# 24 of 56 projection tiles computed in half chunks inside the stick-breaking and delta stages, three PSUM banks a head, mixed heads through DRAM

## The chip, the core and the metric

The kernel runs on one core of a Trainium2 chip. TensorE multiplies into PSUM (8 banks of 512 float32 columns), VectorE, ScalarE and GpSimd work on tiles of 128 partitions, SyncE issues most DMAs. Each engine works off its instructions strictly in the order in which they are written; only semaphores tie them together. The metric is the time of one execution on the device in microseconds, median of several runs.

## The reference

One decoder layer for 512 tokens of width 2048, all in float32:

```python
h = rms_norm(x, norm1_w)
proj = h @ w_in                       # 7168 columns + 16 for the gates
sb_q, sb_k, sb_v = ...                # 8 stick-breaking heads of 128
z = einsum('bhqd,bhkd->bhqk', qb, kf) * scale
log_1mb = where(causal, log_sigmoid(-z), 0.0)
after = cumsum(log_1mb, axis=3, reverse=True) - log_1mb
weights = where(causal, exp(log_sigmoid(z) + after), 0.0)     # @ v
qkv = silu(causal_depthwise_conv(proj[..., GQ, GK, GV], conv_w))
# 8 gated delta heads: l2-normalised q, k; chunkwise triangular inverse, then
# v_new = u_i - w_i @ state;  o = (q_i * exp(gc_i)) @ state + attn_i @ v_new
# state = state * exp(g_last) + k_dec^T v_new
o_gdn = rms_norm(o_gdn, out_norm_w) * silu(gz)
x = x + concatenate([o_sb, o_gdn]) @ w_o
x = x + hierarchical_moe(rms_norm(x, norm2_w), ...)          # 32 experts, top 2
```

## The kernel before

Stages follow each other, with a barrier of all engines between them.

`project_stage`: the activations lie transposed in SBUF as a high and a low part (`hT_hi`, `hT_lo`, 8 MB together), and the output is made transposed, as tiles of 128 features by 512 tokens. 56 tiles in 14 groups of four, a group in four chunks of 4 x 128 rows of `w_in`. A chunk is a DMA of 1 MB to `w_raw` (L270), a rounded copy `w_hi` on ScalarE (L289), the rest `w_lo` on VectorE (L324) and 48 matmuls on TensorE (L347 to L349). Finished groups go from PSUM to `p_stage` (L298) and to `proj_scratch` in DRAM (L314). Tiles 0 to 23 are q, k, v of the stick heads, 24 to 47 q, k, v of the delta heads, 48 to 55 the gate z.

`stick_stage`: four pairs of heads (u = 0, 1), four PSUM banks a head. SyncE loads q, k, v of a pair (`s_qkv`, L415). TensorE makes four logit blocks a head (L536, L539), VectorE and ScalarE the softplus (`s_lg`, `s_spl`), TensorE the cumulated sums (L545, L548), ScalarE the weights (`s_wgt`, L449), TensorE the output (L559), and ScalarE and VectorE leave it as `mix_hi` and `mix_lo` in SBUF. The squares of the next pair (L424), their sums (L519) and inverse roots (L428, L431) are laid in between.

`delta_stage`: four pairs again. A start-up loads `d_raw` and all z tiles, convolves pair 0 (L849, L852), makes gates and level masks. A pair has a head (row matmuls L1022, L1023; differences `d_dt` L902; unit keys `d_kn` L909; products kk and kq L1030, L1031; transposes; first X and Y), six levels of the triangular inverse (L1059, then L1065 and L1067, with ScalarE copying `d_P`, VectorE updating X and Y and doing five convolution steps of the next pair, GpSimd having made the masked blocks of all levels ahead, L714), and a scan over four chunks of 128 tokens (L1074 to L1095) with the sums for the next pair in between. The end is a sum of squares (L1101), its inverse root (L823, L826), the gate (L983), the cast to `mix_hi` (L829) and GpSimd's `mix_lo` (L727).

`out_proj_stage` multiplies the mixed heads with `w_o`; then come routing and the experts, whose weights stream in by DMA.

What sets the order around the change is only how the program is written: each engine's block is a list of steps, with loops over pairs.

## Time and profile before

| | us |
|---|---|
| median of three runs (2494.57 to 2495.84) | 2494.99 |
| the profiled execution | 2492.84 |
| its span, first to last instruction | 2491.0 |
| TensorE busy | 2021.8 (81%) |
| VectorE, ScalarE, GpSimd busy | 579.0, 472.3, 207.9 |

The profile is one execution; matmul durations in it overlap (each is drawn to its end, while the next has begun), so the spacing of starts tells what a stream of them takes. The sum of the prediction is made against the span.

### The profile page before, as it was taken

What the parts mean: (1) busy time and instruction counts of PE and PEld (TensorE: products, weight loads), DVE (VectorE), ACT (ScalarE), POOL (GpSimd) and SP (SyncE); (2) the same over time, 40 slices, a digit from 0 to 9 for tenths busy, and PEclk for the clock granted to TensorE, in tenths of its full rate; (3) what the DMA queues carried; (4) which work ended last, traced back from release to release, by engine and by line L of the source; (5) the groups of instructions that cost most, each with busy time, mean ns of one, the idle gap of its engine ahead of it and who ended that gap; (6) DMA issues with size and microseconds to landing.
All of it is one profiled execution on the core that took longest, in us unless ns stands there. A gap on an engine that the chain in (4) does not pass through costs nothing. (4 is left out here: it accounts for less than half of the span.)

```text
span 2491.0 us, 24739 instructions
## 1 busy us (share of the span) xinstructions
PE 2021.8 (81%) x9406; PEld 1273.6 (51%) x9406; DVE 579.0 (23%) x953; ACT 472.3 (19%) x633; POOL 207.9 (8%) x185
## 2 busy tenths in 40 slices
PE   6999999999886688776998578777777777877874
PEld 5888888888554467656876433222222222222221
DVE  4221222122154755752221400000000000000000
ACT  4222222212254443332111210000000000000000
POOL 0000000000000522440000000000000000000000
PEclk8999999999998688888999679999999999989998
DMA  5333333432112000002420959999999999999994
GB/s 203 118 121 118 121 122 110 135 118 84 42 55 84 23 26 25 0 0 103 151 84 15 420 240 397 416 413 412 410 412 409 398 395 397 390 387 403 412 412 157
DMA packets 120908, 544.25 MB, mean 218 GB/s; under 512 B 19651, under 2 KB 19750, under 8 KB 67366
## 3 DMA queue, kind: packets, MB, share of 16 engines
q1 hardware_dynamic: 109046, 503.85, 51.7%
q0 software_dynamic: 11824, 39.88, 4.8%
q8 instruction: 25, 0.41, 0.1%
q14 instruction: 13, 0.11, 0.0%
HBM read 520.60 MB, written 56.62 MB: 232 GB/s over the span
## 5 line engine op out<-in xcount | busy, mean ns | idle before, releaser
L1669 PE MATMUL ps<-e_raw,x 128*64 128x512 f32 x2016 | 502.1, 650 | 175.3 <-DMA e_raw<-in_w 174.5
L1669 PEld LDWEIGHTS ps<-e_raw,x 128*64 128x64 f32 x2016 | 147.5, 149 | 517.0 <-issue 268.9
L347 PE MATMUL ps<-hT_hi,w_hi 128*128 128x512 f32 x896 | 349.9, 390 | 6.4 <-DVE w_lo L324 6.4
L348 PE MATMUL ps<-hT_lo,w_hi 128*128 128x512 f32 x896 | 349.5, 390 | 0.0
L349 PE MATMUL ps<-hT_hi,w_lo 128*128 128x512 f32 x896 | 349.5, 390 | 0.0
L1678 PE MATMUL ps<-e_raw,e_hT 128*64 128x512 f32 x1008 | 228.2, 597 | 36.5 <-DMA e_raw<-in_w 35.5
L324 DVE TENSOR_TENSOR w_lo<-w_raw,w_hi 128x2048 fp32r<-128x2048 f32 x56 | 128.3, 2292 | 471.6 <-ACT w_hi L289 471.6
L289 ACT ACTIVATE w_hi<-w_raw 128x2048 fp32r<-128x2048 f32 x56 | 107.2, 1916 | 468.5 <-PE ps L349 466.7
L347 PEld LDWEIGHTS ps<-hT_hi,w_hi 128*128 128x128 f32 x896 | 168.9, 189 | 41.5 <-DVE w_lo L324 6.5
L348 PEld LDWEIGHTS ps<-hT_lo,w_hi 128*128 128x128 f32 x896 | 168.9, 189 | 35.1
L349 PEld LDWEIGHTS ps<-hT_hi,w_lo 128*128 128x128 f32 x896 | 168.8, 188 | 35.2
L1678 PEld LDWEIGHTS ps<-e_raw,e_hT 128*64 128x64 f32 x1008 | 67.7, 136 | 185.5 <-issue 113.3
L1624 DVE TENSOR_TENSOR e_hid<-e_act,ps 128x512 f32<-128x512 f32 x16 | 11.0, 687 | 602.7 <-PE ps L1669 602.7
L1181 PE MATMUL ps<-o_hi,mix_hi 128*128 128x512 f32 x256 | 102.1, 399 | 22.3 <-DVE o_lo L1158 22.3
L1551 POOL DMA_INDIRECT out<-x,e_row_i x32 | 51.8, 1618 | 798.9 <-DVE x L1634 629.9
L1182 PE MATMUL ps<-o_hi,mix_lo 128*128 128x512 f32 x256 | 101.5, 397 | 0.0
L1183 PE MATMUL ps<-o_lo,mix_hi 128*128 128x512 f32 x256 | 101.3, 396 | 0.0
L1566 ACT COPY x<-ps 128x512 f32<-128x512 f32 x64 | 34.7, 588 | 334.5 <-PE ps L1653 334.5
L1059 PE MATMUL ps<-d_X,x 128*128 128x128 f32 x384 | 63.1, 324 | 38.2 <-DVE d_X L939 32.1
L1634 DVE TENSOR_SCALAR x<-ps,e_gate 128x1024 f32<-128x1024 f32 x16 | 20.5, 1283 | 265.6 <-PE ps L1678 265.6
L1059 PEld LDWEIGHTS ps<-d_X,x 128*128 128x128 f32 x384 | 57.1, 231 | 41.5 <-POOL x L714 24.8
L1576 ACT ACTIVATE e_act<-ps 128x512 f32<-128x512 f32 x16 | 9.6, 597 | 354.2 <-PE ps L1669 354.2
(292 smaller groups left out, 2044.6 us busy)
## 6 DMA issues: line engine op xcount, KB each, us to landing
e_raw<-in_w SPq DMA_DIRECT2D x378, 1024.0 KB, 20.5
w_raw<-in_w_in SPq DMA_DIRECT2D x56, 1024.0 KB, 5.1
o_raw<-in_w_o SPq DMA_DIRECT2D x16, 1024.0 KB, 5.1
proj_scratch<-p_stage POOLq DMA_DIRECT2D x14, 1024.0 KB, 8.9
s_qkv<-proj_scratch SPq DMA_DIRECT2D x8, 768.0 KB, 4.9
d_raw<-proj_scratch SPq DMA_DIRECT2D x8, 768.0 KB, 4.6
e_pre<-in_w SPq DMA_DIRECT2D x6, 1024.0 KB, 13.9
xs<-in_x SPq DMA_DIRECT2D x4, 1024.0 KB, 10.2
```

Source lines behind the costliest of these rows:

```text
L289: nc.scalar.activation(hi[:, ch % 2], raw[:, ch % RAW], ACT.Copy).then_inc(hi_done, 1)
L324: nc.vector.tensor_tensor(lo[:, ch % 2], raw[:, ch % RAW], hi[:, ch % 2].bitcast(F32), ALU.subtract).then_inc(lo_done, 1)
L347: nc.tensor.matmul(out, hi[:, ch % 2, k, w], hT_hi[:, kt, :], start=kt == 0, stop=False)
L348: nc.tensor.matmul(out, hi[:, ch % 2, k, w], hT_lo[:, kt, :], start=False, stop=False)
L349: mm = nc.tensor.matmul(out, lo[:, ch % 2, k, w], hT_hi[:, kt, :], start=False, stop=kt == KT - 1)
L1059: mm = nc.tensor.matmul(ps[:, 4 * u + 2, cols(c)], blk[u][:, l - 1, c, :], X[u][:, c, :], start=True, stop=True)
L1181: nc.tensor.matmul(out, mix_hi[:, kt, tok], hi[:, ch % 2, k], start=kt == 0, stop=False)
L1182: nc.tensor.matmul(out, mix_lo[:, kt, tok], hi[:, ch % 2, k], start=False, stop=False)
L1183: mm = nc.tensor.matmul(out, mix_hi[:, kt, tok], lo[:, ch % 2, k], start=False, stop=kt == KT - 1)
L1551: pool.indirect_dma_start(out=io.out, out_offset=bass.IndirectOffsetOnAxis(ap=row_i[u][:, 0:1], axis=0), in_=y, in_offset=None, bounds_che ...
L1669: mm = nc.tensor.matmul(ps[HALF[u], bank, :], xT[:, k, HALF[u]], w[:, u, j * FE:(j + 1) * FE], start=k == 0, stop=k == KT - 1)
L1678: mm = nc.tensor.matmul(ps[HALF[u], YB + c, :], hT[:, k, HALF[u]], w[:, u, c * FE:(c + 1) * FE], start=k == 0, stop=k == KC - 1)
```

## The change

The projection stage makes 32 tiles: q, k, v of the stick heads and the first four tiles each of delta q and k. The other 24 are 12 units of two tiles. A new class `Filler` holds their steps: load (0.5 MB, four buffers), split on ScalarE and VectorE, 24 matmuls into PSUM banks 6 and 7, copy to `f_stage`, store. The stick stage works off 32 half chunks, eight a pair, the start-up of the delta stage four, its pairs 0 to 2 four each, all in the head. The activations stay in SBUF through both stages. For banks 6 and 7 each head gives up one bank: logit blocks 1 and 3 share a bank, so steps in the delta head stand in another order (kq apart from kk). For the room in SBUF the masked blocks have two buffers in place of six and z is loaded pair by pair. The mixed heads are written to DRAM, and read into the place of the activations while the last delta pair runs; that pair's own go there directly.

```diff
-N_GRP = 14
+N_GRP = 8
+F_COLS = 2 * P
+F_RAW = 4
+F_BANK = 6
...
+class Filler:
...
+        self.units = [TILE_GV, TILE_GV + 2]
+        self.units += [kind + 2 * i for i in (2, 3) for kind in (TILE_GQ, TILE_GK, TILE_GV)]
+        self.units += [TILE_GZ + 2 * i for i in pairs]
+        self.chunks = 4 * len(self.units)
...
+    def load(self, sp, io, j):
+        if j >= self.chunks:
+            return
+        if j >= F_RAW:
+            sp.wait_ge(self.lo_done, j - F_RAW + 1)
+        col = self.units[j // 4] * P
+        sp.dma_start(self.raw[:, j % F_RAW], io.w_in_v[:, j % 4 * KC:(j % 4 + 1) * KC, col:col + F_COLS]).then_inc(
+            self.raw_in[j % F_RAW], 16)
+    def store(self, sp, io, unit):
+        sp.wait_ge(self.staged, unit + 1)
+        tile = self.units[unit]
+        sp.dma_start(io.proj[tile:tile + 2].rearrange("f p t -> p f t"), self.stage[:]).then_inc(self.stored, 16)
+    def split_hi(self, nc, act, turn, c, first=False):
+        act.wait_ge(self.raw_in[c % F_RAW], turn * 16 + 16)
+        if not first:
+            act.wait_ge(self.mm_done, turn * 4 + (c % 4 - 1))
+        nc.scalar.activation(self.hi[:, c % 2], self.raw[:, c % F_RAW], ACT.Copy).then_inc(self.hi_done, 1)
+    def split_lo(self, nc, dve, turn, c):
+        dve.wait_ge(self.hi_done, turn * 4 + (c % 4 + 1))
+        nc.vector.tensor_tensor(self.lo[:, c % 2], self.raw[:, c % F_RAW], self.hi[:, c % 2].bitcast(F32),
+                                ALU.subtract).then_inc(self.lo_done, 1)
+    def products(self, nc, pe, ps, turn, c, first=False):
+        c = c % 4
+        if c == 0 and not first:
+            pe.wait_ge(self.staged, turn)
+        pe.wait_ge(self.lo_done, turn * 4 + (c + 1))
+        for f in range(2):
+            out, w = ps[:, F_BANK + f, :], slice(f * P, (f + 1) * P)
+            for k in range(KC):
+                kt = c * KC + k
+                nc.tensor.matmul(out, self.hi[:, c % 2, k, w], self.hT_hi[:, kt, :], start=kt == 0, stop=False)
+                nc.tensor.matmul(out, self.hi[:, c % 2, k, w], self.hT_lo[:, kt, :], start=False, stop=False)
+                mm = nc.tensor.matmul(out, self.lo[:, c % 2, k, w], self.hT_hi[:, kt, :], start=False, stop=kt == KT - 1)
+        mm.then_inc(self.mm_done, 1)
+    def out(self, nc, act, ps, turn, first=False):
+        act.wait_ge(self.mm_done, turn * 4 + 4)
+        if not first:
+            act.wait_ge(self.stored, turn * 16)
+        nc.scalar.copy(self.stage[:], ps[:, F_BANK:F_BANK + 2, :]).then_inc(self.staged, 1)
...
+            sp.dma_start(ab_raw[:], io.w_in_v[:, :, IN_COLS - 2 * HEADS:IN_COLS]).then_inc(ab_in, 16)
+            with sp.Fori(1, PAIRS - 1) as pair:
+            for ch in range(BODY):
+                sp.wait_ge(lo_done, (PAIRS - 1) * BODY + (ch - RAW + 1))
+                load(ch, PAIRS - 1, LAST[ch // CH] * P).then_inc(raw_in[ch % RAW], 16)
+            for j in range(F_RAW):
+                fill.load(sp, io, j)
...
+        def tri_bank(u, kb):
+            first = {0: 0, 1: 0, 2: 0, 3: 3 * P}[kb]
+            return ps[:, 3 * u + {0: 1, 1: 0, 2: 2, 3: 0}[kb], first:first + T - kb * P]
...
+            def load_qkv(i):
+                for u in range(2):
+                    if i:
+                        sp.wait_ge(z_done[u], (i - 1) * NT + NT + AHEAD)
+                    sp.dma_start(qkv[u][:], io.proj_qkv[:, :, i * 2 + u:i * 2 + u + 1, :].rearrange(
+            load_qkv(0)
+            for i in range(PAIRS):
+                for c in range(8):
+                    fill.load(sp, io, i * 8 + c + F_RAW)
+                    if c == 1 and i:
+                        fill.store(sp, io, i * 2 - 1)
+                    if c == 2 and i + 1 < PAIRS:
+                        load_qkv(i + 1)
+                    if c == 5:
+                        fill.store(sp, io, i * 2)
+            fill.store(sp, io, PAIRS * 2 - 1)
...
+            def heads(i, first, more):
+                log_part(i, 0)
+                log_part(i, 1)
+                fill.split_hi(nc, act, i * 2, 1, first)
+                log_part(i, 2)
+                log_part(i, 3)
+                split(i, 2)
                 if more:
                     for u in range(2):
                         square(i + 1, u)
+                weights(i, 0)
+                weights(i, 1)
+                split(i, 3)
+                weights(i, 2)
+                split(i, 4)
+                fill.out(nc, act, ps, i * 2, first)
+                weights(i, 3)
+                split(i, 5)
+                if more:
                     for u in range(2):
                         rsqrt_sums(i + 1, u)
+                for u in range(2):
                     act.wait_ge(o_done[u], i + 1)
+                    if not first:
+                        act.wait_ge(mix_out[u], i * 32)
+                    nc.scalar.copy(m_hi[u][:], ps[:, 3 * u, :]).then_inc(mhi_done[u], 1)
+                for c in (6, 7, 8):
+                    split(i, c)
+                fill.out(nc, act, ps, i * 2 + 1)
...
+            def cumulate(i, n):
+                    if kb == 1:
+                        pe.wait_ge(w_done[u], i * NT + 1)
...
+            def heads(i, first, more):
+                logits(i, 0)
+                logits(i, 1)
+                products(i, 0, first)
+                logits(i, 2)
+                logits(i, 3)
+                products(i, 1)
+                cumulate(i, 0)
+                cumulate(i, 1)
+                products(i, 2)
+                cumulate(i, 2)
+                products(i, 3)
+                cumulate(i, 3)
+                products(i, 4)
...
+                products(i, 5)
+                if more:
+                    for u in range(2):
                         turn_v(i + 1, u)
+                products(i, 6)
+                products(i, 7)
...
+            def store_mix(i):
+                for done, tile, dst in (("mh_done", dt, io.mix_hi), ("ml_done", at, io.mix_lo)):
+                    for u in range(2):
+                        sp.wait_ge(m[done][u], i + 1)
+                        sp.dma_start(dst[HEADS + i * 2 + u].bitcast(F32), row(tile[u])).then_inc(m["mix_out"][u], 16)
...
+            for c in range(4):
+                fill.load(sp, io, UNIT * 4 + c + F_RAW)
+            fill.store(sp, io, UNIT)
+            for i in range(PAIRS):
+                load_z(i)
+                if i + 1 < PAIRS:
+                    load(i + 1)
+                    for c in range(4):
+                        fill.load(sp, io, (UNIT + i + 1) * 4 + c + F_RAW)
+                    fill.store(sp, io, UNIT + i + 1)
+                    store_mix(i)
...
+                        if l > 2:
+                            pool.wait_ge(m["P_mm"][u], i * NLV + (l - 2))
+                        pool.tensor_tensor(out=blk[u][(l - 1) % 2][:], in0=at[u][:],
...
+            def load_mix(first, count):
+                for tile, src in ((mix_hi, io.mix_hi), (mix_lo, io.mix_lo)):
+                    pool.dma_start(tile[:, first:first + count, :], src[first:first + count].rearrange(
+                        "e p t -> p e t")).then_inc(mix_in, 16)
...
+            pool.wait_ge(fill.mm_done, fill.chunks)
+            load_mix(0, HEADS)
+            for u in range(2):
+                pool.wait_ge(m["mix_out"][u], 32 * (PAIRS - 1) + AHEAD)
+            load_mix(HEADS, HEADS - 2)
...
+                    elif n == 5:
+                        if more:
+                            silu(i + 1, 1)
+                            square(i + 1, 1)
+                        for u in range(2):
+                            silu_z(i, u)
                         load_exp_and_ln(nc)
...
+                    if more and c % 2:
+                        for u in range(2):
+                            ln_sums(i + 1, u, c // 2, 3 * u + 2)
+                            if c == NT - 1:
+                                rsqrt_sums(i + 1, u)
...
-                for u in range(2):
-                    b = 4 * u
+                if more:
+                    fill.split_lo(nc, dve, i + (UNIT + 1), 1)
...
+                if more:
+                    fill.split_lo(nc, dve, i + (UNIT + 1), 2)
+                for u in range(2):
+                    dve.wait_ge(m["kq_done"][u], i + 1)
+                    nc.vector.tensor_tensor(qk[u][:], dt[u][:], chunks(ps[:, 3 * u, :]), ALU.mult).then_inc(m["qk_done"][u], 1)
...
+                if more:
+                    fill.split_lo(nc, dve, i + (UNIT + 1), 3)
...
+                    if ahead and n == 0:
+                        fill.split_lo(nc, dve, i + (UNIT + 2), 0)
...
+                    sum_squares(0, u, n, 3 * u + 1 + n, True)
+            fill.products(nc, pe, ps, UNIT, 2)
+            fill.products(nc, pe, ps, UNIT, 3)
...
+                    pe.wait_ge(m["rows_done"][u], i * 2 + 1)
+                    nc.tensor.matmul(ps[:, 3 * u, :], s.ones[:], row(row_g[u]), start=True,
+                                     stop=True).then_inc(m["row_mm"][u], 1)
+                if more:
+                    products(i, 0)
+                for u in range(2):
+                    pe.wait_ge(m["on_done"][u], i + AHEAD)
                     pe.wait_ge(m["rows_done"][u], i * 2 + 2)
+                if more:
+                    products(i, 1)
...
+                        mm = nc.tensor.matmul(ps[:, 3 * u, cols(c)], kn[u][:, cols(c)], qn[u][:, cols(c)], start=True, stop=True)
+                    mm.then_inc(m["kq_done"][u], 1)
```

ScalarE in the stick stage, from the last logarithms of a pair to its last weights. Before (`s_sq` are the squares for the next pair, `s_wgt` the weights):

```order
L437 ACTIVATE s_lg<-s_lg 128x512 x2
L441 ACTIVATE s_lg<-s_lg,one 128x512 x2
L423 ISA
L424 ACTIVATE s_sq<-s_qkv 128x1024 x2
L449 ACTIVATE s_wgt<-ps 128x128 x2
L449 ACTIVATE s_wgt<-ps 128x256 x2
L449 ACTIVATE s_wgt<-ps 128x384 x2
L449 ACTIVATE s_wgt<-ps 128x512 x2
```

After; `f_hi` is the split of a half chunk, `f_stage` the copy of a finished unit:

```order
L558 ACTIVATE s_lg<-s_lg 128x512 x2
L562 ACTIVATE s_lg<-s_lg,one 128x512 x2
L163 ACTIVATE f_hi<-f_raw 128x1024
L542 ACTIVATE s_sq<-s_qkv 128x1024 x2
L569 ACTIVATE s_wgt<-ps 128x128 x2
L569 ACTIVATE s_wgt<-ps 128x256 x2
L163 ACTIVATE f_hi<-f_raw 128x1024
L569 ACTIVATE s_wgt<-ps 128x384 x2
L163 ACTIVATE f_hi<-f_raw 128x1024
L188 COPY f_stage<-ps 128x1024
L569 ACTIVATE s_wgt<-ps 128x512 x2
L163 ACTIVATE f_hi<-f_raw 128x1024
```

The squares kept their place in front of the first weights; five steps of the filler stand between the others.

SyncE's DMAs in the stick stage, after, from its first row to the fifth half chunk's store, with what each waits for (`f_lo` the low part of a half chunk, `lo_done` and `z_done1` the logits of head 0 and 1, the first under an older semaphore's name; before, this queue held only the `s_qkv` loads):

```order
L511 DMA s_qkv<-proj_scratch 128x3x512 x2
L150 DMA f_raw<-in_w_in 128x4x256 [waits f_lo] x3
L511 DMA s_qkv<-proj_scratch 128x3x512 [waits lo_done]
L511 DMA s_qkv<-proj_scratch 128x3x512 [waits z_done1]
L150 DMA f_raw<-in_w_in 128x4x256 [waits f_lo] x3
L156 DMA proj_scratch<-f_stage 128x2x512 [waits f_staged]
L150 DMA f_raw<-in_w_in 128x4x256 [waits f_lo] x4
```

The loads of the second pair's `s_qkv` stand behind the third weight load of the stage, which waits for a low part (`f_lo`).

VectorE in the head of a delta pair, from the first product of `d_at` (decay times row) to the first Y. Before:

```order
L917 TENSOR_TENSOR d_at<-d_dt,ps 128x512
L921 TENSOR_TENSOR d_at<-d_at,ps 128x512
L922 TENSOR_TENSOR d_qk<-d_dt,ps 128x512
L917 TENSOR_TENSOR d_at<-d_dt,ps 128x512
L921 TENSOR_TENSOR d_at<-d_at,ps 128x512
L922 TENSOR_TENSOR d_qk<-d_dt,ps 128x512
L925 SCALAR_TENSOR_TENSOR d_Y<-d_at,lvl 128x512 x2
L930 TENSOR_TENSOR d_Y<-d_Y,ident 128x512 x2
```

After, from the first low part (`f_lo`) to the third:

```order
L167 TENSOR_TENSOR f_lo<-f_raw,f_hi 128x1024
L1160 TENSOR_TENSOR d_at<-d_dt,ps 128x512
L1163 TENSOR_TENSOR d_at<-d_at,ps 128x512
L1160 TENSOR_TENSOR d_at<-d_dt,ps 128x512
L1163 TENSOR_TENSOR d_at<-d_at,ps 128x512
L166 REGISTER_ALU
L167 TENSOR_TENSOR f_lo<-f_raw,f_hi 128x1024
L1168 TENSOR_TENSOR d_qk<-d_dt,ps 128x512 x2
L1171 SCALAR_TENSOR_TENSOR d_Y<-d_at,lvl 128x512 x2
L1176 TENSOR_TENSOR d_Y<-d_Y,ident 128x512 x2
L166 REGISTER_ALU
L167 TENSOR_TENSOR f_lo<-f_raw,f_hi 128x1024
```

Three low parts (`f_lo`) stand in the row now, and the two kq products (`d_qk`) moved behind both heads' `d_at`.

## Rows read from the trace of the kernel before

**Rows 1.** the page's head: length and number of instructions

```profile
span 2491.0 us, 24739 instructions
```

**Rows 2.** stretches by stage; columns in the first row, clock as share

```profile
core 0: us, PE busy (x) PEld busy (x) DVE busy (x) ACT busy (x) POOL busy (x), PEclk, DMA share, GB/s
40.00:649.00 609.00, 609.00 (x2682) 504.13 (x2681) 124.10 (x55) 126.67 (x68) 10.08 (x13) 1.00 0.35 111
662.00:792.00 130.00, 105.44 (x416) 69.89 (x416) 60.13 (x128) 70.37 (x129) 0.00 (x0) 0.92 0.14 49
792.00:1164.00 372.00, 266.99 (x1668) 227.65 (x1668) 222.15 (x372) 136.21 (x257) 121.43 (x92) 0.82 0.07 23
1500.00:2491.00 991.00, 749.27 (x3288) 254.29 (x3284) 70.60 (x233) 57.01 (x87) 66.68 (x46) 0.93 0.97 390
```

**Rows 3.** ScalarE in order of time, projection stage: start, us, what

```profile
50.91 1.92 ACT L289 ACTIVATE w_hi<-w_raw 128x2048 fp32r<-128x2048 f32 x1 [14.56 <-PE ps L349]
61.79 1.92 ACT L289 ACTIVATE w_hi<-w_raw 128x2048 fp32r<-128x2048 f32 x1 [8.96 <-PE ps L349]
```

**Rows 4.** ScalarE in order of time, middle pairs of the stick stage

```profile
709.80 0.51 ACT L437 ACTIVATE s_lg<-s_lg 128x128 f32<-128x128 f32 x2 [5.33 <-DVE s_lg L497]
...
722.18 1.06 ACT L424 ACTIVATE s_sq<-s_qkv 128x1024 f32<-128x1024 f32 x1 [1.14 <-DMA s_qkv<-proj_scratch]
...
740.14 0.51 ACT L437 ACTIVATE s_lg<-s_lg 128x128 f32<-128x128 f32 x2 [5.32 <-DVE s_lg L497]
```

**Rows 5.** stretches: a stick pair; then head, levels, scan of a delta pair

```profile
679.36:704.18 24.82, 23.45 (x100) 15.61 (x100) 11.42 (x27) 16.86 (x32) 0.00 (x0) 1.00 0.18 64
912.79:938.56 25.77, 12.53 (x65) 10.04 (x65) 23.17 (x30) 9.43 (x25) 16.96 (x12) 0.77 0.00 0
938.56:976.29 37.73, 35.72 (x272) 35.01 (x273) 27.30 (x47) 12.32 (x20) 13.35 (x11) 0.89 0.06 21
976.29:998.01 21.72, 18.38 (x80) 12.33 (x81) 4.14 (x13) 10.56 (x19) 0.00 (x0) 0.84 0.11 36
```

**Rows 6.** DMA issue to landing: `s_qkv`, and the smallest loads

```profile
DMA to landing us min/median/max: 3.9/4.9/6.7
...
alog<-in_gdn_a_log SPq DMA_DIRECT2D x1, 4.0 KB, 2.2
```

**Rows 7.** TensorE in order of time: first matmuls of levels 1, 3, 4, 5

```profile
938.56 3.78 PE L1059 MATMUL ps<-d_X,x 128*128 128x128 f32 x16 [8.05 <-DVE d_X L939]
...
954.02 3.65 PE L1059 MATMUL ps<-d_X,x 128*128 128x128 f32 x16 [1.30 <-DVE d_Y L949]
...
961.03 2.18 PE L1059 MATMUL ps<-d_X,x 128*128 128x128 f32 x16
...
966.57 2.18 PE L1059 MATMUL ps<-d_X,x 128*128 128x128 f32 x16
```

**Rows 8.** groups of instructions; then the tile `d_kn` (minimum, median, maximum); GpSimd in time

```profile
L324 DVE TENSOR_TENSOR w_lo<-w_raw,w_hi 128x2048 fp32r<-128x2048 f32 x56 | 128.3, 2292 | 471.6 <-ACT w_hi L289 471.6
...
L909 DVE TENSOR_TENSOR d_kn<-d_cv,d_sq x8: 677/1212/1748, 835.7 to 1093.7; 128x512 f32<-128x512 f32 x8
...
928.70 16.21 POOL L714 TENSOR_TENSOR x<-d_at,lvl 128x512 f32<-128x512 f32 x11 [1.17 <-DVE d_at L921]
```

**Rows 9.** end of a delta pair in order of time: ScalarE, GpSimd, VectorE

```profile
916.09 1.22 ACT L829 CAST mix_hi<-d_at 128x512 f32 x2 [1.52 <-DVE d_at L983]
...
916.92 2.49 POOL L727 TENSOR_TENSOR mix_lo<-d_at,mix_hi 128x512 f32 x2 [49.92 <-ACT mix_hi L829]
...
916.47 2.15 DVE L902 TENSOR_SCALAR d_dt<-ps,gcc 128x128 f32<-128x128 f32 x8
```

**Rows 10.** TensorE in order of time, start-up of the delta stage

```profile
828.83 1.91 PE L1022 MATMUL ps<-d_row_g,ones 128*128 128x512 f32 x2
```

**Rows 11.** ScalarE in order of time, scan of a delta pair

```profile
977.45 1.28 ACT L90 ACT_TABLE_LOAD   x1
...
986.50 1.12 ACT L751 ACTIVATE d_sq<-ps,eps 128x1024 f32<-128x1024 f32 x1
```

573 lines of the change are left out of this document (325 added, 248 removed).

## Prediction

> **What bounds the kernel now.** I read the page's head first, then the stretches by stage. The span is 2491.0 us [rows 1]; the profiled run took 2492.84 us and the median of the runs shown is 2494.99, so I forecast a change of the span and add it to 2495. The stretches [rows 2] show three regimes ahead of the experts. The projection (40 to 649) is TensorE alone: busy all 609 us at full clock. The stick stage (662 to 792) has TensorE busy 105.4 of 130 us, the delta stage (792 to 1164) 267 of 372 us at a mean clock of 0.82. From 1500 on the expert weights arrive at 390 GB/s with DMA 97% busy; the change leaves that half alone, and the routing and output projection too. So the question is how many of the projection's microseconds fit into the 25 us and 105 us in which TensorE stands still, and what the interleaving does to the chains there.
>
> **What leaves the projection.** One chunk there is 48 matmuls; the high-part copies of ScalarE, which follow the chunks one for one, start 10.88 us apart [rows 3]. 24 of 56 tiles are 24 of 56 chunks: 24 x 10.88 = **261.1 us** go from that stage. They come back as 48 half chunks (24 matmuls, two banks) of 5.44 us: 32 in the stick stage (174.1 us), 16 in the delta stage (87.0 us). The splits of 1024 columns (ScalarE 1.06 us [rows 4], VectorE half of 2.29, 1.15 us [rows 8]), the loads of 0.5 MB four chunks ahead and the copies of 1 MB units out of PSUM (two banks, as long as the 1.12 us of the same shape in [rows 11]) lie beside matmuls as long as each engine reaches them in its queue in time.
>
> **Stick stage.** Pairs of heads follow each other every 30.34 us (709.80 to 740.14) [rows 4]. The stretch 679.36 to 704.18 [rows 5] is nearly one pair's TensorE work at full clock: 23.45 busy, and 0.5 for the first product before it: 24.0 us. The rest of the 30.3 is waiting and a half-clock phase. With 8 half chunks between the steps TensorE has 24.0 + 43.5 = 67.5 us of work a pair, and each round trip to ScalarE and VectorE lies under a 5.44 us chunk, so the old waits go: 6.3 us in a pair like this, 22 in all four (24.6 us of the stage's window are idle [rows 2], less 7 in its start-up, which has no chunks, and 4 for half clock come on top).
> A new one comes. SyncE now issues the loads of the next pair's q, k and v behind a weight load that waits for the third low part of the unit, and ScalarE has the squares of that data in front of the first weights. I follow a pair from its first half chunk at 0: logits end at 9.3, chunk 1 at 14.8, two cumulations at 16.7, chunk 2 at 22.1. The third low part comes after the last softplus on VectorE: log parts end at 13.5 on ScalarE, split 14.5, low part 15.9. Then SyncE issues 0.5 MB of weights, then two loads of 768 KB. Before, the second head's squares started 6.7 us after its load could go (row at 722.18 [rows 4]; landing 3.9 to 6.7 us [rows 6]). With the weights in front and two issues I take 8.5 us: squares end at 25.6, first weights at 26.1. The cumulation that reuses that bank waits from 22.1: 4 us idle. Idle time costs again afterwards: after 8.05 us without work 16 matmuls take 3.78 us, where they take 2.18 in a run without a gap [rows 7]. I put 1.7 us on it: **5.7 us a pair**, three times, 17 us. The ends are 0 (the data lands by 17, as with 3.9 us and nothing in front) and 9 us. So the stage covers 22 - 17 = 5 of 174 us and grows by **169 us**.
>
> **Delta stage.** The first half chunk, and three more, go into the start-up. There the row matmuls of pair 0 follow the sums of head 1 (828.83 [rows 10]). Chunks 0 and 1 lie in the early idle time, but chunks 2 and 3 now stand between those sums and the row matmuls: 10.9 us, and 1.8 for the low part and copies in the VectorE and ScalarE queues: +12.7.
> A pair then has three parts [rows 5]: head 25.77 us (TensorE busy 12.5), six levels 37.73 (busy 35.7), scan 21.72. All four half chunks of a pair stand in the head. Its own TensorE work is 9.7 us at full clock (12.53 at a mean of 0.77), so 31.5 us with the chunks, and no less. The mixed heads now leave through DRAM, and the next pair may write `dt` only when both stores have landed. Counted from the end of the last sum of squares (912.79): the cast ends 3.9 and 4.5 us in, GpSimd's differences 5.4 and 6.6 [rows 9], and a store of 256 KB takes between 2.2 (4 KB) and 4.9 us (768 KB) [rows 6], I take 3.3: the second head's differences on VectorE start at 10, where those of both heads ran from 3.7 to 5.8 [rows 9]. Keys follow at 14.2 and 16.5, so TensorE stands from 10.6 (chunk 0 and the row matmuls done) to 14.2. Chunk 1 waits for a low part behind the keys, 18.5 to 25; then come kq and transposes to 27.7, chunk 2 to 33.1, transposes to 34.9, chunk 3 to 40.3. The head becomes 40.3 us: +14.5 against 21.8 us of chunks. In pair 0 there is no store to wait for: +7.7.
> The levels I leave as they are: their first one gains about 2 us of clock because TensorE no longer comes from idle, and the VectorE split inside the first and GpSimd's products, now spread over four levels in two buffers, take it back.
> The scan gets longer. ScalarE has the SiLU of two `z` tiles (512 columns, 0.6 us each by the squares' 1.06 for 1024) before the first value copy, and at the last step two logarithms of 512 columns and two exponentials of 1024 (about 3.3 us, by 1.12 for 1024 columns [rows 11]; 2.7 of it past the wait there was) before the final squares; with one more half-clock phase (1.7) **+5.6** each in three pairs. The last pair has no chunk; it waits for the stores (+5.3), for four loads issued by GpSimd (+1.7), and for two table loads of 1.28 us [rows 11] and the SiLU, which it did not have (3.8, of which 1.5 lie beside a wait: +2.3).
> Sum: 12.7 + 7.7 + 2 x 14.5 + 3 x 5.6 + 9.3 = **75.5 us** against 87.0 moved.
>
> **The sum.** -261.1 + 169 + 75.5 = -16.6 us, so 2478 us.
>
> **Rivals.**
> (a) *The two waits on DMAs don't appear.* If q, k, v land by 17 us and the stores in time, the 17 us of the stick stage and about 5 us in each of three delta pairs stay saved: -16.6 - 17 - 15 = -49, 2446 us. For it: the median landing is 4.9 us. Against it: both loads stand behind work that ends late.
> (b) *Slower: VectorE becomes the bound in the delta levels and head.* VectorE's product of two SBUF tiles takes 677 ns at best and up to 1748 ns next to GpSimd, which ran products from 928.70 on for 16 us [rows 8]. A level that begins with a wait for VectorE took 7.0 us (954.02 to 961.03), one without 5.5 (961.03 to 966.57) [rows 7]. If levels 4 and 5 go to 7.0 in three pairs, that is +9; if the three splits of each of three heads take 3.0 us instead of 1.2 on the path to the next chunk, +16. Together +25: 2503 us. It decides from the point where VectorE's work in a level (3.4 us of convolutions, 1.6 of updates, 0.5 of slack) is stretched by more than a tenth. For it: so little slack. Against it: GpSimd has only 2.5 us per level now, not all of it.
> The Trainium skill (SBUF — State Buffer, Who interferes with whom) says that VectorE with two SBUF inputs and a GpSimd instruction reading SBUF lock each other out for a whole instruction. By that rule a split starting beside a product of 1.3 us ends 1.3 us late, not 1.8, and rival (b) would come to +21 instead of +25. That VectorE is stretched the rows show; which of the two forms it takes they leave open.
> (c) *TensorE's clock pays more than I count.* In the delta stage it is granted 0.82 on average. If dense chunks keep it up in levels and scan of all pairs, the 37.73 us of levels lose some 4 us (their clock is 0.89) and the scans 3: another 25 us beside (a), 2420 us.
> (d) *The covers and the new waits cancel within 5 us.* Delta at its upper bounds (stores 4.6 us, a low part late at each chunk, +4 a pair) or 9 us in the stick pairs would do: 2490 to 2500.
> (e) That the change doesn't do what it says is excluded by the order of instructions.
>
> **How the numbers follow.** The forecast (2462 to 2490) has 0.42, (a) 0.22, (c) 0.06, (d) 0.12, (b) and other ways above 2500 0.18. A measurement of this kernel tells 0.2%, 5 us, from no change. Faster 0.70, same 0.12, slower 0.18. The range takes in (a) and (b): 2440 to 2508.
>
> **What would show it.** Projection shorter by 261 us within 1. Stick pairs every 73 us with ScalarE waiting about 5 us for `s_qkv` in the middle; 67 to 68 would be (a). Delta heads of 40 us with a VectorE wait on a DMA of the mixed tiles at their start; levels of 38 us, 41 would be (b). The start of the output projection must not wait for the mixed heads (7 MB loaded during a 75 us pair). I would be wrong above all if half chunks took longer than 5.44 us between the fp32 products, or if the order of queues makes a low part late at every chunk of the stick stage: 1 us each is 32 us there.

## The result: 2457.9 us, 37 us less, where 17 us less were forecast

The changed kernel takes 2457.92 us (median; 2456.28 to 2459.5) against 2494.78 us of the kernel before on the same chip (2493.58 to 2495.84): ratio 0.9852, 95% interval 0.9835 to 0.9869. The forecast was 2478, its range 2440 to 2508. Direction and range held, the size did not: the gain is more than twice the one forecast. The profiled execution has this head (before: [rows 1]):

```profile
span 2454.7 us, 24653 instructions
```

The spans differ by 36.3 us. The stretches by stage, with the columns of [rows 2], which they answer to; the cuts lie at the same places of the program, the experts' one at the same distance from the end:

```profile
core 0: us, PE busy (x) PEld busy (x) DVE busy (x) ACT busy (x) POOL busy (x), PEclk, DMA share, GB/s
40.00:386.70 346.70, 346.70 (x1530) 286.97 (x1530) 69.09 (x31) 70.11 (x38) 5.56 (x7) 1.00 0.34 111
399.70:678.40 278.70, 261.82 (x1113) 197.74 (x1114) 97.92 (x157) 107.77 (x165) 6.90 (x13) 0.98 0.34 104
678.40:1121.00 442.60, 366.72 (x2125) 304.88 (x2123) 240.48 (x386) 161.90 (x293) 126.66 (x97) 0.90 0.21 68
1463.70:2454.70 991.00, 746.81 (x3282) 253.52 (x3278) 70.65 (x233) 56.93 (x87) 66.66 (x46) 0.93 0.97 389
```

The experts' half is as it was. The next table follows TensorE's queue from mark to mark, in both traces: start of the gate products, first row product of a delta pair ("head" begins), first product of level 1, first product of the scan (which ends with the row product of the next pair), last sum of squares, end.

| stretch | before | after | change | forecast |
|---|---|---|---|---|
| first projection product to gates | 612.1 | 349.7 | -262.4 | -261.1 |
| gates, stick stage, delta start-up | 179.8 | 357.1 | +177.3 | +181.7 |
| head of pair 0 | 24.8 | 32.0 | +7.1 | +7.7 |
| heads of pairs 1 and 2 | 51.6 | 74.4 | +22.8 | +29.0 |
| levels of pairs 0 to 2 | 113.0 | 112.5 | -0.6 | 0 |
| scans of pairs 0 to 2 | 65.0 | 78.8 | +13.8 | +16.8 |
| last pair, to its last sum | 71.9 | 77.2 | +5.3 | +9.3 |
| from there to the end | 1335.9 | 1336.0 | +0.1 | 0 |

The changes add up to -36.4 (before rounding), the forecasts to -16.6. No single term is wrong by the whole 20 us: the heads and the last pair miss by 10, the stick stage with the start-up by 4, the scans by 3, the rest by 2.

**Stick stage.** ScalarE and then TensorE in order of time, a middle pair (before: [rows 4]):

```profile
489.29 0.51 ACT L558 ACTIVATE s_lg<-s_lg 128x128 f32<-128x128 f32 x2 [0.40 <-DVE s_lg L635]
...
511.79 1.06 ACT L542 ACTIVATE s_sq<-s_qkv 128x1024 f32<-128x1024 f32 x1 [7.50 <-DMA s_qkv<-proj_scratch]
...
561.62 0.51 ACT L558 ACTIVATE s_lg<-s_lg 128x128 f32<-128x128 f32 x2 [0.40 <-DVE s_lg L635]
```

```profile
515.14 1.62 PE L711 MATMUL ps<-s_spl,ntri 128*128 128x384 f32 x2 [2.68 <-ACT s_wgt L569]
...
587.48 0.89 PE L711 MATMUL ps<-s_spl,ntri 128*128 128x384 f32 x2 [2.72 <-ACT s_wgt L569]
```

A pair takes 561.62 - 489.29 = 72.3 us. The wait that the forecast named is there: ScalarE stands 7.5 us for q, k and v, TensorE 2.7 us for the weights behind them, where 4 were forecast. Behind that wait the two products take 1.62 us in this pair, at half clock, and 0.89 us in the next, at full clock.

**Delta stage.** Stretches: head of pair 0, then head, levels and scan of pair 1 (before: [rows 5], [rows 10]):

```profile
743.84:775.79 31.95, 31.95 (x161) 25.72 (x160) 19.89 (x29) 11.49 (x25) 11.49 (x8) 1.00 0.45 149
...
839.94:877.16 37.22, 34.90 (x161) 27.60 (x160) 22.22 (x33) 12.90 (x28) 14.01 (x10) 0.92 0.44 141
877.16:915.46 38.30, 33.03 (x274) 32.27 (x272) 32.97 (x47) 13.46 (x21) 17.33 (x12) 0.96 0.04 14
915.46:942.13 26.67, 19.39 (x81) 12.88 (x82) 4.25 (x14) 12.28 (x23) 0.00 (x0) 0.79 0.00 0
```

The first head is TensorE without a gap at full clock: 32.0 us. The second is 5.2 us longer. What it waits for, on VectorE and then on TensorE, and how long the stores take from issue to landing (last row):

```profile
847.14 1.14 DVE L1145 TENSOR_SCALAR d_dt<-ps,gcc 128x128 f32<-128x128 f32 x4 [3.63 <-DMA mix_lo_scratch<-d_at]
848.43 1.12 DVE L1145 TENSOR_SCALAR d_dt<-ps,gcc 128x128 f32<-128x128 f32 x4
```

```profile
852.56 3.60 PE L1287 MATMUL ps<-d_kn 128*128 128x128 f32 x16 [2.33 <-DVE d_kn L1152]
```

```profile
mix_lo_scratch<-d_at SPq DMA_DIRECT2D x6, 256.0 KB, 2.0
```

The stores land after 2.0 us, and both heads' differences go one behind the other, 7.2 and 8.5 us after the head's start. TensorE's own wait is 2.3 us, and its next 16 products take 3.60 us where they take 1.95 in pair 0. The two together are the 4.0 us that this head pays for the stores.

In the levels the sum is unchanged (37.73 in [rows 5], 38.30 here), but not what it is made of: TensorE was busy 35.7 of 37.7 at a clock of 0.89, now 33.0 of 38.3 at 0.96, and VectorE went from 27.3 to 33.0 us. So there a faster TensorE waits for a slower VectorE.

### The profile page after: what moved, and what is told of

Read it like the earlier page. It is cut to its first block and busy times, and to the rows that moved or that the text cites. A ratio compares the mean times of both kernels' runs of the same rounds, so it can differ in the third digit from the quotient of the medians.

```text
span 2454.7 us, 24653 instructions
## 1 busy us (share of the span) xinstructions
PE 2011.6 (82%) x9406; PEld 1261.0 (51%) x9406; DVE 583.1 (24%) x977; ACT 481.3 (20%) x679; POOL 218.0 (9%) x199
## 5 line engine op out<-in xcount | busy, mean ns | idle before, releaser
L432 PE MATMUL ps<-hT_hi,w_hi 128*128 128x512 f32 x512 | 200.0, 391 | 6.5 <-DVE w_lo L409 6.5
L434 PE MATMUL ps<-hT_hi,w_lo 128*128 128x512 f32 x512 | 199.7, 390 | 0.0
L433 PE MATMUL ps<-hT_lo,w_hi 128*128 128x512 f32 x512 | 199.7, 390 | 0.0
L1947 PEld LDWEIGHTS ps<-e_raw,e_hT 128*64 128x64 f32 x1008 | 67.6, 136 | 186.0 <-issue 112.5
L179 PE MATMUL ps<-hT_hi,f_hi 128*128 128x512 f32 x384 | 158.4, 413 | 2.7 <-PEq L88 2.7
L180 PE MATMUL ps<-hT_lo,f_hi 128*128 128x512 f32 x384 | 152.7, 398 | 0.0
L181 PE MATMUL ps<-hT_hi,f_lo 128*128 128x512 f32 x384 | 152.7, 398 | 0.0
L1450 PE MATMUL ps<-o_hi,hT_hi 128*128 128x512 f32 x256 | 101.7, 397 | 23.0 <-DVE o_lo L1426 23.0
L432 PEld LDWEIGHTS ps<-hT_hi,w_hi 128*128 128x128 f32 x512 | 96.5, 188 | 26.5 <-DVE w_lo L409 6.6
L1451 PE MATMUL ps<-o_hi,hT_lo 128*128 128x512 f32 x256 | 101.3, 396 | 0.0
L1452 PE MATMUL ps<-o_lo,hT_hi 128*128 128x512 f32 x256 | 101.1, 395 | 0.0
```

The costliest lines, as they stand in the source:

```text
L179: nc.tensor.matmul(out, self.hi[:, c % 2, k, w], self.hT_hi[:, kt, :], start=kt == 0, stop=False)
L180: nc.tensor.matmul(out, self.hi[:, c % 2, k, w], self.hT_lo[:, kt, :], start=False, stop=False)
L181: mm = nc.tensor.matmul(out, self.lo[:, c % 2, k, w], self.hT_hi[:, kt, :], start=False, stop=kt == KT - 1)
L432: nc.tensor.matmul(out, hi[:, ch % 2, k, w], hT_hi[:, kt, :], start=kt == 0, stop=False)
L433: nc.tensor.matmul(out, hi[:, ch % 2, k, w], hT_lo[:, kt, :], start=False, stop=False)
L434: mm = nc.tensor.matmul(out, lo[:, ch % 2, k, w], hT_hi[:, kt, :], start=False, stop=kt == KT - 1)
```

## The experiments

All of them start from the changed kernel; times are to be held against its 2457.9, ratios are against the kernel before. Single runs of one kernel lie 2 to 9 us apart, so differences of 3 us between totals say nothing and the stretches decide.

### The loads of q, k and v ahead of the third weight load

```diff
                 for c in range(8):
+                    if c == 2 and i + 1 < PAIRS:
+                        load_qkv(i + 1)
                     fill.load(sp, io, i * 8 + c + F_RAW)
                     if c == 1 and i:
                         fill.store(sp, io, i * 2 - 1)
-                    if c == 2 and i + 1 < PAIRS:
-                        load_qkv(i + 1)
```

> The loads of the next pair's q, k and v stand ahead of the third weight load on SyncE, so they wait only for the last logits, some 6 us earlier. Theory A (the load behind the third low part is what TensorE's 2.7 us of idle time and about 1 us of half clock a pair come from): three stick pairs fall from 72.4, 72.3 and 71.2 to 68.6 to 69.0 us each, sum -10, 2448 us. Theory B (ScalarE and VectorE are late with the weights anyway): pairs stay above 71 us, within 3 us of 2458.

2445.96 us, ratio 0.9814 (0.9797 to 0.983). Two stick pairs as stretches:

```profile
483.96:551.96 68.00, 68.00 (x297) 52.08 (x296) 25.30 (x41) 27.31 (x42) 2.11 (x4) 1.00 0.39 117
551.96:619.97 68.01, 68.01 (x297) 52.09 (x296) 25.25 (x41) 27.30 (x42) 2.11 (x4) 1.00 0.38 116
```

Theory A, and a little beyond it: with the wait gone TensorE is busy without a gap at full clock. The second and third pair lose 4.3 and 3.2 us. The first goes from 72.4 to 67.6 us, but part of that is a half-clock phase at its start, ahead of the wait. The three pairs together are 12.4 us shorter, the total 12.0. The forecast had 5.7 each, 17.

### The mixed heads in tiles that are free

```diff
-                for done, tile, dst in (("mh_done", dt, io.mix_hi), ("ml_done", at, io.mix_lo)):
+                for done, tile, dst in (("mh_done", Pm, io.mix_hi), ("ml_done", X, io.mix_lo)):
...
-                    dve.wait_ge(m["mix_out"][u], i * 32 + AHEAD)
+                    dve.wait_ge(m["fin_done"][u], i + AHEAD)
...
                     dve.wait_ge(m["L_done"][u], i + 1)
+                    dve.wait_ge(m["mix_out"][u], i * 32 + AHEAD)
```

> The two parts of the mixed heads are written into d_P and d_X, free at that time, so the next pair may write dt without waiting for the stores. Theory A (the store wait is what stands between the delta heads of pairs 1 and 2, 37.2 us, and their TensorE work): heads of 33.0 to 33.5 us, last pair 3 us shorter, sum -11, 2447 us. Theory B (the keys are late because VectorE's operations run next to GpSimd's differences and masks): heads of 35.5 us or more, sum -4 or less, 2454 us or more.

2446.99 us, 0.9819 (0.9803 to 0.9835). The heads of pairs 1 and 2:

```profile
839.78:873.02 33.24, 33.24 (x161) 26.20 (x160) 23.51 (x33) 13.03 (x28) 14.86 (x10) 0.96 0.47 158
937.71:971.11 33.40, 32.82 (x160) 25.90 (x161) 23.59 (x33) 12.39 (x28) 14.85 (x10) 1.00 0.28 94
```

Theory A: 37.2 to 33.2 and 33.4, and the last pair's head 28.0 to 23.3. The price of storing from `dt` and `at` is 3.9 us a head and 4.7 in the last, 12.5 together. The total shows 10.9 of it, since the levels of pair 1 took 40.2 us here.

### The masks of levels 3 to 6 on one column

```diff
-                        pool.tensor_tensor(out=blk[u][(l - 1) % 2][:], in0=at[u][:],
-                                           in1=lvl[:, l, :].unsqueeze(1).broadcast_to([P, NT, P]),
+                        w = P if l < 3 else 1
+                        pool.tensor_tensor(out=blk[u][(l - 1) % 2][:, :, 0:w], in0=at[u][:, :, 0:w],
+                                           in1=lvl[:, l, 0:w].unsqueeze(1).broadcast_to([P, NT, w]),
```

> GpSimd's mask products of levels 3 to 6 write one column of each block instead of 128 (this part of the computation is left out); all waits stay. Theory A (in the levels TensorE runs at full clock but waits 5.4 us a pair for VectorE, whose convolutions are stretched from 786 to 1027 ns next to these products): convolutions back to about 0.8 us, levels of 33 to 34 us instead of 37.7 in three pairs, sum -12, 2446 us. Theory B (the levels are bound by TensorE, and 37.7 us is what they took before too): levels within 0.5 us of 37.7, 2457 us.

These masks are left out here, so the values are wrong. The total, 2496.64 us, can't be read: from the output projection on this run took 53 us longer, presumably because wrong values are routed otherwise, which no run shows. Up to there it is 11.7 us ahead. The levels, 33.65, 33.66 and 33.66 us:

```profile
777.76:811.41 33.65, 31.59 (x273) 30.85 (x271) 26.49 (x47) 13.37 (x21) 8.07 (x12) 1.00 0.05 17
```

VectorE's groups in the levels of pair 0: kernel before, changed kernel, this one:

```profile
L852 DVE SCALAR_TENSOR_TENSOR d_cv<-d_raw,taps,d_cv 128x512 f32<-128x512 f32 x18 | 13.1, 786 | 0.0
```

```profile
L1093 DVE SCALAR_TENSOR_TENSOR d_cv<-d_raw,taps,d_cv 128x512 f32<-128x512 f32 x18 | 17.5, 1027 | 0.0
...
L167 DVE TENSOR_TENSOR f_lo<-f_raw,f_hi 128x1024 fp32r<-128x1024 f32 x1 | 2.1, 2117 | 0.0
```

```profile
L1094 DVE SCALAR_TENSOR_TENSOR d_cv<-d_raw,taps,d_cv 128x512 f32<-128x512 f32 x18 | 14.7, 876 | 0.0
...
L167 DVE TENSOR_TENSOR f_lo<-f_raw,f_hi 128x1024 fp32r<-128x1024 f32 x1 | 1.2, 1217 | 0.0
```

Theory A: GpSimd's masks, which two buffers now spread over the levels, stretch VectorE's convolutions and the split (2.12 us for 1.22). They cost 4.0, 4.6 and 2.8 us of the levels of pairs 0 to 2. It is the mechanism of rival (b). Of the third by which the convolutions are longer than before (786 to 1027 ns) the masks explain some two thirds: without them they take 876 ns, not the 786 expected, and GpSimd's row products still run beside them. The clock hid all this: at full clock TensorE runs the levels in 33.7 us, 4 less than before.

The prediction left open which form the stretching takes. GpSimd's mask and VectorE's split, in the changed kernel:

```profile
782.37 1.27 POOL L913 TENSOR_TENSOR d_row_b<-d_at,lvl 128x512 f32<-128x512 f32 x1 [2.94 <-PE ps L1327]
```

```profile
782.60 2.12 DVE L167 TENSOR_TENSOR f_lo<-f_raw,f_hi 128x1024 fp32r<-128x1024 f32 x1
```

The mask ends at 783.64. A split that waits for that end and then runs its 1.22 us ends at 784.86; it ended at 784.72. The Trainium skill (SBUF — State Buffer, Who interferes with whom) says that VectorE with two SBUF inputs and a GpSimd instruction that reads SBUF contend for a shared pair of ports, and that this pair is an exclusive lock. With the lock held by the mask, which was issued first, the trace agrees for this pair of instructions.

### ScalarE's order around the scan

```diff
+                    if n == 3:
+                        for u in range(2):
+                            silu_z(i, u)
...
-                        for u in range(2):
-                            silu_z(i, u)
...
-                    if more and c % 2:
+                    if more and c == 1:
                         for u in range(2):
                             ln_sums(i + 1, u, c // 2, 3 * u + 2)
-                            if c == NT - 1:
-                                rsqrt_sums(i + 1, u)
...
                     nc.scalar.activation(row(dt[u]), ps[:, 3 * u + 1, :], ACT.Square).then_inc(m["osq_done"][u], 1)
+                if more:
+                    for u in range(2):
+                        ln_sums(i + 1, u, 1, 3 * u + 2)
+                        rsqrt_sums(i + 1, u)
```

> On ScalarE the logarithms and exponentials of the next pair's sums at the last scan step stand behind the final squares, and the SiLU of z moves from the end of the levels to the fourth level. Theory A (they are on the path: 2.9 us of wait at the last sum of squares, 1.1 of the first value copy, and the half clock after them): scans of 22.0 to 23.0 us instead of 26.5, 26.7 and 24.4, sum -10, 2448 us. Theory B (the squares are early but the logarithms then delay the final norm by the same 3 us): scans lose only 1 us each, 2455 us.

2445.21 us, 0.981 (0.9794 to 0.9826). The scans take 24.3, 24.4 and 23.2 us, 2.2 to 2.4 less each, between the theories. TensorE in order of time at the end of the first:

```profile
832.36 1.98 PE L1372 MATMUL ps<-d_dt,ones 128*128 128x512 f32 x4 [0.24 <-ACT d_dt L1059]
836.83 2.26 PE L1278 MATMUL ps<-d_row_g,ones 128*128 128x512 f32 x3 [2.49 <-ACT d_at L1066]
```

The wait of 2.93 us ahead of the last sums of squares is down to 0.24, but the row products behind them now wait 2.49 us for the final logarithm, which stands behind the moved ones: half moved, half saved. The last pair's scan falls from 15.0 to 11.6; it has no logarithms to move, only the SiLU of z and the table load that went with it.

### One matmul a bank instead of twelve

```diff
-            for k in range(KC):
+            for k in range(1):
                 kt = c * KC + k
-                nc.tensor.matmul(out, self.hi[:, c % 2, k, w], self.hT_hi[:, kt, :], start=kt == 0, stop=False)
-                nc.tensor.matmul(out, self.hi[:, c % 2, k, w], self.hT_lo[:, kt, :], start=False, stop=False)
-                mm = nc.tensor.matmul(out, self.lo[:, c % 2, k, w], self.hT_hi[:, kt, :], start=False, stop=kt == KT - 1)
+                mm = nc.tensor.matmul(out, self.lo[:, c % 2, k, w], self.hT_hi[:, kt, :], start=kt == 0, stop=c == 3)
```

> Of the 24 matmuls of each half chunk one per bank is left (so the values of 24 tiles are not computed, and the experts' half may route otherwise; only the stages ahead of it are read). Loads, splits, copies, stores and all waits stay. It prices the rebuilt stages without the products. Theory A (part of what the delta stage grew by is the rebuilding itself: stores, table loads, logarithms in the scan): pair 1 of the delta stage takes 92 to 96 us, head 30, levels 37.7, scan 26.5, against 85.2 of the kernel before and 102.2 with the products; the stick pairs 32 to 35 us. Theory B (the rebuilding is free, the growth is what of the products finds no cover): pair 1 of 86 to 88 us, stick pairs 30.5.

The total, 2344.41 us, is not read, as most products are left out. Head, levels and scan of pair 1 of the delta stage:

```profile
744.81:774.69 29.88, 15.38 (x73) 11.09 (x72) 25.00 (x33) 12.78 (x28) 15.71 (x10) 0.79 0.49 164
774.69:813.90 39.21, 33.32 (x272) 32.58 (x272) 33.36 (x48) 13.45 (x21) 17.46 (x12) 0.96 0.06 22
813.90:840.39 26.49, 19.20 (x81) 12.74 (x81) 4.26 (x14) 12.29 (x23) 0.00 (x0) 0.79 0.00 0
```

In the delta stage theory A: 95.6 us a pair. Of the 17.0 us by which pair 1 grew, 10.4 are the rebuilding (8 of its matmuls are left) and 6.6 are all that the other 88 (20.4 us) cost. In the stick stage both theories failed: its second and third pair took 54.2 and 52.3 us, not 30 to 35. TensorE's two longest waits there:

```profile
486.38 1.22 PE L179 MATMUL ps<-hT_hi,f_lo 128*128 128x512 f32 x2 [4.62 <-DVE f_lo L167]
495.92 1.62 PE L709 MATMUL ps<-s_spl,ntri 128*128 128x384 f32 x2 [8.32 <-ACT s_wgt L567]
```

So the rebuilding alone, with splits and loads woven into ScalarE's, VectorE's and SyncE's queues, lengthens a stick pair by 22 to 24 us, and the products hide nearly all of that. The 8.3 us are the weights behind q, k and v again: ScalarE waits 7.5 us for that data here too. The 16 matmuls that are left in a pair are 3.7 us of the sum. With the wait for q, k and v gone, as in the run above, TensorE has no gap in the second and third pair.

### The fourth half chunk away from the levels

```diff
                 if more:
                     products(i, 2)
+                    products(i, 3)
...
                     tp.then_inc(m["vt_done"][u], 1)
-                if more:
-                    products(i, 3)
```

> The fourth half chunk of each delta head stands right behind the third, ahead of the transposes, and no longer between them and level 1. Theory A (that chunk covers VectorE's 2.6 us for X and Y and keeps the clock up into the levels): TensorE waits 2.6 us or more ahead of level 1 and has its first 16 products at half clock, head and levels together 4 us longer in pairs 0 to 2, sum +12, 2470 us. Theory B (its place is indifferent, the wait only moves): 2456 to 2460 us.

2463.86 us, 0.988 (0.9863 to 0.9898): 6 us slower than the changed kernel, between the theories. Head and levels of pair 0 take 73.9 us against 69.6, of pairs 1 and 2 1.5 more each. The wait ahead of level 1 is 0.84 us and not 2.6, so level 1 is not what suffers. The mean clock of pair 0's levels is 0.92 against 1.00 with the chunk in its place; that this is the whole cause was not tested.

### Rows of the split weights 512 columns apart

```diff
-        self.hi = ctx.enter_context(nc.sbuf_tensor("f_hi", [P, 2, KC, F_COLS], F32R, side="right"))
-        self.lo = ctx.enter_context(nc.sbuf_tensor("f_lo", [P, 2, KC, F_COLS], F32R, side="right"))
+        both = ctx.enter_context(nc.sbuf_tensor("f_hi", [P, 2, KC, 2, F_COLS], F32R, side="right"))
+        self.hi, self.lo = both[:, :, :, 0, :], both[:, :, :, 1, :]
```

> f_hi and f_lo share one tile in which their rows of 256 columns alternate, so the rows of one lie 512 columns apart as in the projection; nothing else moves. Theory A (a matmul of a half chunk takes 0.232 us and not the 0.227 of the projection because its weights are read with another pitch): half chunks of 5.44 us, 48 times 0.13, 6 us less, 2452 us. Theory B (the pitch has nothing to do with it): 0.232 us a matmul, 2458 us.

2454.83 us, 0.9846 (0.9828 to 0.9864), 3.1 us below the changed kernel and as far from the one theory as from the other. The trace decides: the matmuls of a half chunk still follow each other every 0.232 us, and their drawn length stays 398 ns (390 in the projection). Theory B; the cause of the longer matmul stays open.

### Convolutions out of the levels, twice

Four steps into the head between the splits:

```diff
-        PER_LEVEL = 5
+        EARLY = [(0, 0, 0), (0, 0, 1), (0, 1, 0), (0, 1, 1)]
+        LATE = [step for step in CONV if step not in EARLY]
+        PER_LEVEL = 4
...
                     fill.split_lo(nc, dve, i + (UNIT + 1), 2)
+                    for step in EARLY:
+                        conv(i + 1, *step)
```

> Four of the 24 convolution steps of the next pair move from the levels to VectorE's gaps in the delta head, four a level are left for levels 1 to 5. Theory A (VectorE bounds the levels at 37.7 us while TensorE needs 33.7 at full clock): levels of 34 to 35 us, heads as before, since TensorE bounds them, sum -9, 2449 us. Theory B (VectorE has no room in the head): heads 3 us longer, levels 3 shorter, 2458 us.

2455.26 us, 0.9855 (0.9834 to 0.9876). Heads as before, levels only 0.5 to 0.9 shorter: the last four steps still stood ahead of the last level's update, beside GpSimd's four row products, and the scan still waited 2.4 us for them. So both theories missed. The second time eight steps stand behind X, and two, not four, ahead of the last level's update:

```diff
-        PER_LEVEL = 5
+        CUT = [0, 8, 10, 14, 18, 22, 24, 24]
...
+                if more:
+                    for step in CONV[CUT[0]:CUT[1]]:
+                        if step[1:] == (0, 0):
+                            dve.wait_ge(m["vt_done"][step[0]], i + 1)
+                        conv(i + 1, *step)
                 for n, l in enumerate(LV):
...
-                        for step in CONV[n * PER_LEVEL:(n + 1) * PER_LEVEL]:
+                        for step in CONV[CUT[n + 1]:CUT[n + 2]]:
```

> Eight of the 24 convolution steps of the next pair stand behind X in the delta head, where VectorE waits 8 us for level 1; the levels keep 2, 4, 4, 4, 2 and 0 steps. Theory A (VectorE bounds the levels; a move only helps if it also frees the last level, which the run with four steps moved left with 2.4 us of wait): levels of 33.7 to 34.5 us in pairs 0 to 2 instead of 37.7, 38.3 and 36.5, heads as before, sum -10, 2448 us. Theory B (the steps are stretched by GpSimd wherever they stand): levels 36.5 us or more, 2455 us or more.

2441.83 us, 0.9789 (0.9773 to 0.9805), 16 us less. The levels take 33.2, 33.2 and 32.5 us:

```profile
872.46:905.63 33.17, 31.54 (x273) 30.97 (x272) 27.39 (x39) 12.84 (x21) 15.45 (x11) 1.00 0.04 16
```

Theory A, from the other side than the masks: the same products at full clock, with little waiting for VectorE; ahead of the scan the wait falls from 2.4 to 0.2 us. Number and place of the steps changed together, so how much of the gain each of them has is not shown.

### Together

> Three edits together: loads of q, k, v first, the mixed heads in d_P and d_X, the order on ScalarE around the scan. Theory A (three waits at different places of TensorE's queue, so their prices add): -12, -11 and -12.7, 2422 us within 4; stick pairs 68.0, heads of pairs 1 and 2 33.3, scans 24.3. Theory B (the clock decides: with the short waits gone it falls elsewhere, in the levels, as pair 1's levels of 40 to 41 us in each single edit hint): 2430 us or more.

2421.6 us, 0.9711 (0.9694 to 0.9727); stick pairs 68.0, heads 34.0, scans 24.3, 24.1 and 22.5, levels 37.8 where single edits had shown 40 to 41. Theory A.

> The same three and the eight convolution steps behind X. Theory A (all four waits add): 2412 us within 5, levels of 34 us. Theory B (with VectorE's waits gone from the levels nothing is left there, but the three edits together have taken part of it): 2418 us or more.

2410.4 us, 0.9663 (0.9647 to 0.9679): theory A. Head, levels and scan of pair 1:

```profile
821.70:855.42 33.72, 33.72 (x161) 26.44 (x161) 27.41 (x41) 13.45 (x29) 14.89 (x10) 0.95 0.47 156
855.42:888.68 33.26, 31.62 (x274) 31.01 (x272) 27.50 (x39) 13.90 (x23) 15.47 (x11) 1.00 0.04 16
888.68:910.50 21.82, 15.58 (x82) 10.59 (x82) 4.31 (x13) 11.01 (x22) 1.16 (x2) 1.00 0.00 0
```

The four edits save 12.0 + 10.9 + 12.7 + 16.1 = 51.7 us one by one and 47.5 together. This pair takes 88.8 us with four half chunks in it; before it took 85.2 without.

## Why the prediction missed the size

- **Projection**: -261.1 forecast, -262.4 measured. Right.
- **Stick pairs**: right in mechanism, off in size. 73.2 us a pair forecast, 72.3 measured. The wait stood where it was put, but TensorE's idle time was 2.7 us and not 4, and only one of three pairs showed half clock behind it; its price is 4.3 and 3.2 us in the second and third pair where the step said 5.7. Against that, a half chunk is 24 times 0.232 us, 5.57 and not 5.44. The prediction named this as what would make it wrong above all; it cost 48 x 0.13 = 6 us and was outweighed.
- **Start-up** (the last three half chunks run behind the stick stage's last output products, so the table has both as one: +177.3 for +181.7) and head of pair 0 (+7.1 for +7.7): no more than the stick pairs' error. Head 0 took 32.0 us, TensorE's work and nothing else; the prediction has 31.5 for it and does not show how +7.7 follows.
- **The step that failed most: the heads behind a store, in pairs 1 and 2 and in the last.** It said: the second head's differences start at 10, keys at 14.2 and 16.5, chunk 1 runs from 18.5 to 25, the head becomes 40.3 us, and the last pair's head grows by 7.0. Measured: differences at 7.2 and 8.5, the products of both heads' keys from 12.6 without a gap, chunk 1 from 16.0 to 21.8, head 37.2, last pair's head +2.2. These heads are 6 of the 20 us and the last pair is 4 more. In the heads of pairs 1 and 2, 3.1 us each were charged too much, in three places. The second head's differences start 1.5 us earlier than forecast, mostly because the stores landed after 2.0 us instead of 3.3 (3.3 lay between 2.2 for 4 KB and 4.9 for 768 KB in [rows 6]; 256 KB was at the small end). Its unit query and key take 1.3 us and not the 2.4 that they took before. And chunk 1 runs at full clock, as the half clock fell on the 16 products ahead of it: 0.6 us. The wait as a whole costs 3.9 us a head by the experiment. The second head's query and key, before and after:

```profile
921.55 1.75 DVE L906 SCALAR_TENSOR_TENSOR d_qn<-d_cv,d_sq 128x512 f32<-128x512 f32 x1
923.23 0.68 DVE L909 TENSOR_TENSOR d_kn<-d_cv,d_sq 128x512 f32<-128x512 f32 x1
```

```profile
852.43 0.68 DVE L1149 SCALAR_TENSOR_TENSOR d_qn<-d_cv,d_sq 128x512 f32<-128x512 f32 x1
853.03 0.68 DVE L1152 TENSOR_TENSOR d_kn<-d_cv,d_sq 128x512 f32<-128x512 f32 x1
```

In the last pair no chunk covers VectorE, and a gain was not counted: GpSimd's twelve masks used to run one behind the other from the head on, beside VectorE's operations ([rows 8]); eight of them now wait for the levels. VectorE's group for X in the last pair, before and after:

```profile
L939 DVE TENSOR_TENSOR d_X<-d_X,ident 128x512 f32<-128x512 f32 x2 | 3.4, 1760 | 0.0
```

```profile
L1187 DVE TENSOR_TENSOR d_X<-d_X,ident 128x512 f32<-128x512 f32 x2 | 1.3, 676 | 0.0
```

From the differences to level 1 this head takes 20.9 us where it took 22.1, and GpSimd's four loads, for which 1.7 us were charged, are already in that. With the store wait removed too, the last head took 23.3 us, 2.5 less than in the kernel before. The prediction moved these masks to the levels and charged them there, without crediting the place that they left. In the heads of pairs 1 and 2 this gain does not show, as TensorE has no gap there from chunk 1 to level 1.
- **Levels**: forecast unchanged, and they were, but the step "gain about 2 us of clock, ... take it back" had half of each side. The runs without masks and with moved convolutions show about 4 us on each (levels of 33.7 and 33.2 us at full clock). A small sum of two larger terms came out by their balance, which is luck.
- **Scans**: +5.6 each forecast, +4.9, +5.0 and +3.9 measured. The logarithms and the SiLU are part of the cause as said; moving them gives back 2.2 to 2.4 us a scan and all 3.4 in the last pair. In the other pairs the final norm still stands behind them on ScalarE, so the experiment does not price them in full.
- **Rivals**: (a), 2446, is nearer to the result than the forecast, but its mechanism isn't what happened: both DMA waits appeared, worth 12 and 12.5 us where it had 17 and 15. The mechanism of (b) was there in the levels; its other half was not, as the splits in the heads took 1.2 us and not 3. What it cost was paid for by the higher clock in the levels, which is the mechanism of (c). The 25 us of (c) don't follow from its 4 and 3 us a pair, which give 21 in three pairs and 28 in four.

Seven of the eight terms in the table erred to the dear side. The common trait, as I read it: every wait was charged in full with a half-clock phase behind it, and what the same edit relieved was not sought. In a sum of many terms made like this the errors don't cancel.

## What to carry to other kernels

When dense work is put into the gaps of a latency chain, ask of every stretch which is longer, the dense engine's own work or the rebuilt chain: in the stick stage the rebuilt pair without its products takes 22 to 24 us more than before, and that is nearly all hidden; in the delta heads 2 us of waiting cost 4. The same weaving that keeps TensorE busy makes another engine the bound elsewhere, and an unchanged stage time can hide it: compare busy times and the granted clock, not the sum alone. Before paying for a buffer's store wait, look for a tile that is dead at that moment. And once a queue is the bound, look at its last step too: four steps moved and four left ahead of the last update gained less than 1 us a pair, eight moved and two left gained 4 to 5.
